# Inverting 32-row blocks of the gated DeltaNet: substitution over 16 rows and a first level by small TensorE products

## The chip, the cores and the metric

The kernel runs on the 8 cores of one Trainium2 chip. The sequence has 1024 tokens. Each core computes the outputs of 128 of them and receives a window that ends with its own tokens, with zeros ahead; it repeats the keys, values and states of the earlier tokens for itself, and no core talks to another. All cores run the same program. The metric is the time on the device in microseconds (us) of the slowest core.

## The reference, cut to what matters

One layer of a decoder: RMS norm, one input projection, three groups of heads (stick-breaking attention, gated DeltaNet, HGRN2), an output projection and a SwiGLU part, all in f32. The change is in the DeltaNet. Per head and chunk it solves a unit lower triangular system:

```python
m = jnp.where(strict, jnp.einsum("bnhid,bnhjd->bnhij", k_beta, k) * decay, 0.0)
rhs = jnp.concatenate([v_beta, k_beta * jnp.exp(gc)[..., None]], axis=-1)
sol = lax.linalg.triangular_solve(m, rhs, left_side=True, lower=True, unit_diagonal=True)
```

The kernel uses chunks of 128 tokens and forms the inverse T of (I + m) for each, as 16 matrices of 128x128 per half of the sequence (4 chunks by 4 heads).

## The kernel before

The program goes through the sequence in two halves of 512 tokens, `th` 0 and 1. Each half is a list of products (`PRODUCTS`): the input projection in pieces named after what they make: AB (gates), K, V (DeltaNet), SK, SV, SBQ (attention), F, HI, HGQ (HGRN2). `product` issues one of them on TensorE, and takes a list of smaller steps that are put between its eight contraction steps: `(5, lambda: ...)` is issued after step 5. Every engine has its own program written out by hand, in order; semaphores tie them together, so an engine that waits holds all that stands behind it on that engine. f32 precision comes from splitting weights and activations into a high and a low part: ScalarE makes the high part (`split_high`, L612), GpSimd the low part (`split_low`, L484), and each step of a product has three matmuls (L1485 to L1487, or L1538 to L1540).

Weights pass through a ring of 4 places (`ring_load`, L306, L309), issued by SyncE (SP). A place is loaded again when its last product is done (`dense_done`). SP's program is one queue: `for kind, h, what in (...)` issues all ring loads whose place is free by product `(kind, h)`, and then the named step: the decays, the blocks, or the inverses.

T is made so, once per half:

- `scaled_keys` puts m transposed into `mt`. `store_blocks` and `load_blocks` send the 32x32 diagonal blocks through DRAM, so that each of the 64 (16 matrices, 4 blocks) lies in one partition, in `s_m`; GpSimd writes unit matrices into `s_t`.
- `substitute` on VectorE (L1115, L1116) does forward substitution in all 64 partitions at once: 31 steps of two instructions, of (31-i)(i+1) elements for step i, each waiting for the one before it. It runs in two pieces in the first half (steps 0 to 3, one `stage_values`, the rest) and in three in the second, with `stick_left` of the attention behind step 16.
- `turned_inverses` on ScalarE (L722) waits for the whole substitution (`sub`) and writes the transposed copy.
- `store_inverses` (L341, L343) and `load_inverses` (L351, L354) on SP send both through DRAM into `t64` (rows) and `tt` (transposed): 3 and 4 DMAs.
- `level_32` and `level_64` on TensorE, with `level_x32`, `level_y32`, `level_x64`, `level_y64` on VectorE, join the 32-row blocks into 64 and 128 rows. In the first half they stand in the products K(1,0) and K(1,1), in the second in HI(1,1) and Q(1,0). bank 6 and 7 of PSUM hold their results.
- `key_state`, `residual`, `new_value`, `new_state` then run the recurrence over the chunks.

Beside this, VectorE runs `forgets` (L1182 to L1195, scans for HGRN2) behind the substitution; it waits for ScalarE's `forget_logs` (L731 to L737), which stand behind the eviction of F(th,1) and the weight splits that belong to it. In the second half the attention goes through `scores` (L1684, TensorE), `sticks` (L764, L766, ScalarE), `stick_left` (L1210, VectorE), `attend` (L517, GpSimd), `turn_weights` (L1695, TensorE), `weights` (L771, ScalarE) and `weigh` (L1705, TensorE), head by head. After the inverses of the first half SP issues `gains` (L385): 12 small loads that repeat a row over all partitions.

## Time and profile before

| what | value |
|---|---|
| time, median of 3 runs | 545.84 us (544.56 to 554.8) |
| profiled execution, span of the slowest core (core 2) | 545.6 us |
| spans of the 8 cores | 524.0 to 545.6 us |
| TensorE matmuls, weight loads, busy | 3017 and 3017; 84% and 71% |
| VectorE, ScalarE, GpSimd busy | 65%, 47%, 37% |
| substitution: L1115 and L1116, 62 instructions each | 36.3 and 31.2 us |
| instruction packets by DMA (queue q8) | 24, 0.39 MB |

The profiled execution's time is its span and what lies around it; the median of the runs is 0.2 us above the span. Busy time is that of the engine's own instructions; an engine can be busy and still not set the end. The timeline of an engine gives each instruction with its start in us from the span's start, its duration, its line in the kernel, the tiles it writes and reads, and in brackets how long the engine stood idle before it and what released it. "issue" as releaser means that the profile shows nothing that the engine waited for. PEclk is the granted clock of TensorE, 1.00 for 2.4 GHz and 0.50 for 1.2.

### The profile page before, as it was taken

The numbers are of one execution on the slowest core, as the hardware profiler recorded it, in microseconds if no ns is written. First come the engines' busy times: TensorE is split into PE (matmuls) and PEld (weight loads), VectorE is DVE, ScalarE is ACT, GpSimd is POOL, SyncE is SP. The second block draws the span as 40 slices with busy tenths as digits, with TensorE's granted clock in tenths as the row PEclk, the third lists the DMA queues.
The fourth block names the chain that finished last, engine by engine and source line by source line (L and its number), as shares of the span: only waits on it lengthen the run. The fifth ranks groups of instructions, "written<-read, shape, count | busy, mean of one in ns | idle before, by whom it ended". The sixth has DMA issues, their size and how long they took to land.

```text
span 545.6 us, 7788 instructions; the slowest of 8 cores (524.0 to 545.6 us)
## 1 busy us (share of the span) xinstructions
PE 456.0 (84%) x3017; PEld 386.6 (71%) x3017; DVE 352.8 (65%) x566; ACT 257.7 (47%) x441; POOL 203.8 (37%) x129
## 2 busy tenths in 40 slices
PE   1796959999757497879989769899999897988894
PEld 1685848898636376758877557799774786987883
DVE  1687976599962277596599946526475884446552
ACT  4586374534333052374532264243534774466552
POOL 7163627376103033345272331105000534654663
PEclk9997998999968789898999877979999899999999
DMA  8832531425025211412443151039999999999701
GB/s 203 231 110 41 111 120 40 96 62 152 1 57 112 60 41 45 141 44 79 97 97 117 38 106 44 2 80 250 351 254 293 313 259 312 287 289 312 279 2 38
DMA packets 83172, 75.94 MB, mean 139 GB/s; under 512 B 15856, under 2 KB 76864, under 8 KB 82880
## 3 DMA queue, kind: packets, MB, share of 16 engines
q1 hardware_dynamic: 83136, 75.45, 49.9%
q8 instruction: 24, 0.39, 0.3%
q14 instruction: 12, 0.10, 0.1%
HBM read 73.33 MB, written 2.11 MB: 138 GB/s over the span
## 4 chain that ended last, share of the span: by engine, by line
PE 35%; DVE 29%; DMA 12%; issue 10%; ACT 7%; SPq 3%; POOL 3%; POOLq 1%; DVEq 0%; ACTq 0%
DVE area L1070 8%; DVE area L1115 5%; DMA ring_plain<-in_w_down 5%; DVE pages L1116 5%; PE banks L1485 3%; PE banks L1851 3%; PE banks L1852 2%; DMA pages<-in_w_down 2%; PE banks L1853 2%; PE banks L1486 2%; PE banks L1487 2%; DMA pages<-decay_rows 2%; DVE area L1068 2%; SPq L309 2%; PE banks L1837 2%
## 5 line engine op out<-in xcount | busy, mean ns | idle before, releaser
L484 POOL TENSOR_TENSOR ring_l<-ring_plain,ring_h 128x1024 fp32r<-128x1024 f32 x32 | 80.3, 2516 | 160.1 <-ACT ring_h L612 160.1
L1485 PE MATMUL banks<-act_h,ring_h 128*128 128x512 f32 (+1 forms) x200 | 85.5, 427 | 9.5 <-ACT area L649 9.5
L1486 PE MATMUL banks<-act_l,ring_h 128*128 128x512 f32 (+1 forms) x200 | 80.4, 402 | 0.0
L1487 PE MATMUL banks<-act_h,ring_l 128*128 128x512 f32 (+1 forms) x200 | 80.2, 401 | 0.0
L1070 DVE SCALAR_TENSOR_TENSOR area<-area 128x512 f32<-128x512 f32 (+1 forms) x60 | 71.4, 1189 | 2.1
L1485 PEld LDWEIGHTS banks<-act_h,ring_h 128*128 128x128 f32 x200 | 40.3, 202 | 19.0 <-ACT area L649 10.0
L1487 PEld LDWEIGHTS banks<-act_h,ring_l 128*128 128x128 f32 x200 | 40.0, 200 | 8.5
L1486 PEld LDWEIGHTS banks<-act_l,ring_h 128*128 128x128 f32 x200 | 40.5, 203 | 6.5
L1538 PE MATMUL banks<-ring_h,act_h 128*128 128x256 f32 x128 | 39.3, 307 | 2.6 <-ACT area L657 2.6
L612 ACT ACTIVATE ring_h<-ring_plain 128x1024 fp32r<-128x1024 f32 x32 | 33.6, 1053 | 11.6 <-DMA ring_plain<-in_w_in 11.6
L1115 DVE TENSOR_TENSOR area<-pages 64x31 f32<-64x31 f32 (+15 forms) x62 | 36.3, 585 | 2.0
L1540 PE MATMUL banks<-ring_h,act_l 128*128 128x256 f32 x128 | 37.5, 293 | 0.0
L1539 PE MATMUL banks<-ring_l,act_h 128*128 128x256 f32 x128 | 37.4, 292 | 0.0
L713 ACT ACTIVATE area<-area 128x512 f32<-128x512 f32 (+1 forms) x20 | 11.4, 568 | 50.7 <-DVE area L1070 50.6
L1116 DVE TENSOR_TENSOR pages<-pages,area 64x31 f32<-64x31 f32 (+15 forms) x62 | 31.2, 503 | 2.1
L1538 PEld LDWEIGHTS banks<-ring_h,act_h 128*128 128x128 f32 x128 | 25.8, 201 | 5.5 <-ACT area L657 3.0
L1851 PE MATMUL banks<-pages_rounded 128*128 128x256 f32 x96 | 28.2, 294 | 0.0
L1852 PE MATMUL banks<-pages_rounded 128*128 128x256 f32 x96 | 27.9, 290 | 0.0
L1068 DVE TENSOR_SCALAR area<-area 128x512 f32<-128x512 f32 (+1 forms) x20 | 12.3, 616 | 21.0 <-ACT area L630 19.1
L1539 PEld LDWEIGHTS banks<-ring_l,act_h 128*128 128x128 f32 x128 | 25.8, 201 | 0.1
L1540 PEld LDWEIGHTS banks<-ring_h,act_l 128*128 128x128 f32 x128 | 25.8, 201 | 0.0
L523 DVE TENSOR_TENSOR pages_rounded<-pages,pages_rounded 128x2048 fp32r<-128x2048 f32 x6 | 13.7, 2291 | 16.6 <-ACT pages_rounded L806 16.5
(339 smaller groups left out, 1173.6 us busy)
## 6 DMA issues: line engine op xcount, KB each, us to landing
ring_plain<-in_w_in SPq DMA_DIRECT2D x46, 512.0 KB, 4.9
ring_plain<-in_w_down SPq DMA_DIRECT2D x6, 1024.0 KB, 12.9
pages<-in_w_up SPq DMA_DIRECT2D x5, 1024.0 KB, 16.6
act_plain<-in_w_gate SPq DMA_DIRECT2D x5, 1024.0 KB, 13.6
pages<-in_x SPq DMA_DIRECT2D x8, 512.0 KB, 10.0
act_plain<-in_w_out SPq DMA_DIRECT2D x2, 2048.0 KB, 17.4
pages<-in_w_gate SPq DMA_DIRECT2D x3, 1024.0 KB, 15.2
ring_plain<-in_w_gate SPq DMA_DIRECT2D x3, 1024.0 KB, 14.0
```

The source lines that it names most:

```text
L484: signal(e.tensor_tensor(whole_, ring_plain[:, 1, r % NR], ring_h[:, r % NR].bitcast(F32), ALU.subtract), "ring_low")
L1070: ins = e.scalar_tensor_tensor(out=dst, in0=raw[:, n % 2, tap:tap + width], scalar=cw[:, tap, ch:ch + 1], in1=dst, op0=ALU.mult, op1=ALU.add)
L1115: settle(e, e.tensor_tensor(tmp, column, row, ALU.mult), "dve_own")
L1116: ins = e.tensor_tensor(below, below, tmp, ALU.subtract)
L1485: e.matmul(to[:, cols], wh[:, k, :], act_h[:, half, k, cols], start=(k == 0), stop=False, skip_group_check=True)
L1486: e.matmul(to[:, cols], wh[:, k, :], act_l[:, half, k, cols], start=False, stop=False, skip_group_check=True)
L1487: mm = e.matmul(to[:, cols], wl[:, k, :], act_h[:, half, k, cols], start=False, stop=(k == KT - 1), skip_group_check=True)
L1538: e.matmul(part, act_h[:, th, k, cols], wh, start=(k == 0), stop=False)
L1539: e.matmul(part, act_h[:, th, k, cols], wl, start=False, stop=False)
L1540: mm = e.matmul(part, act_l[:, th, k, cols], wh, start=False, stop=(k == KT - 1))
L1851: e.matmul(dst, xh, wh, start=start, stop=False, skip_group_check=True)
L1852: e.matmul(dst, xl, wh, start=False, stop=False, skip_group_check=True)
```

## The change

The substitution stops at 16 rows. `substitute` handles the two 16x16 diagonal blocks of each 32x32 block in one instruction (`both_blocks`), so it has 15 steps of 2(15-i)(i+1) elements. A new level makes 32-row inverses out of them on TensorE after they have come back through DRAM: `level_16` part 0 multiplies the blocks of `mt` by the first 16 columns of the block inverses, `level_x16` (VectorE) keeps the lower rows with the mask `low_rows`, part 1 makes both products, `level_y16` (VectorE) subtracts the one into `t64`, `turned_16` (ScalarE) writes the negated other into `tt`. `load_inverses` loads a fourth block of rows. In the second half the inverses are moved in SP's list from F(1,1) to SV(1,1), ahead of the ring loads whose places F(1,0) and F(1,1) set free; and the substitution is not split any more.

```diff
+    S = B // 2
...
+        def solved(b, cols):
+            first = (b % 2) * B
+            return t64[b * B:(b + 1) * B, :, first + cols.start:first + cols.stop]
+        def both_blocks(v, first, *dims):
+            return bass.AP(v.tensor, v.offset + first, [[v.ap[0][0], NM * NB], [S * B + S, 2], *dims])
...
-            for b, dst in enumerate((t64[0:B, :, 0:B], t64[B:2 * B, :, B:2 * B], t64[2 * B:3 * B, :, 0:B])):
-                e.dma_start(dst, t_dram[th][:, b].rearrange("m r c -> r m c")).then_inc(sem("inv_loaded"), 16)
+            for b in range(NB):
+                e.dma_start(solved(b, slice(0, B)), t_dram[th][:, b].rearrange("m r c -> r m c")).then_inc(sem("inv_loaded"), 16)
...
-                for kind, h, what in (("K", 2, "store decays"), ("K", 3, "load decays"), ("V", 2, "blocks"), ("F", 1, "inverses"), ("HI", 1, "")):
+                inverses_after = ("SV", 1) if th else ("F", 1)
+                for kind, h, what in (("K", 2, "store decays"), ("K", 3, "load decays"), ("V", 2, "blocks"), (*inverses_after, "inverses"), ("HI", 1, "")):
...
+        def turned_16(e, th):
+            e.wait_ge(sem("level16_done"), 2 * th + 2)
+            for b in range(NB):
+                rows = slice(b * B, b * B + S)
+                ins = e.activation(tt[rows, :, b * B + S:(b + 1) * B], bank(6)[rows, 0:NM * S].rearrange("p (m c) -> p m c", c=S), ACT.Copy, scale=-1.0)
+            signal(ins, "level16_t")
...
             unit_splits(e, ("AB", 1, 0))
+            turned_16(e, 0)
             unit_act(e, ("K", 1, 0))
...
             weights(e, 3)
+            turned_16(e, 1)
             unit_act(e, ("HI", 1, 0))
...
-                rows, cols = B - 1 - i, i + 1
+                rows, cols = S - 1 - i, i + 1
...
+                column = both_blocks(s_m[th], i * B + i + 1, [1, rows], [0, cols])
+                row = both_blocks(s_t[th], i * B, [0, rows], [1, cols])
+                below = both_blocks(s_t[th], (i + 1) * B, [B, rows], [1, cols])
...
+        def level_x16(e, th):
+            e.wait_ge(sem("level16_done"), 2 * th + 1)
+            signal(e.tensor_scalar(x16, bank(6)[:, 0:NM * S].rearrange("p (m c) -> p m c", c=S), low_rows, None, ALU.mult), "level16")
+        def level_y16(e, th):
+            e.wait_ge(sem("level16_done"), 2 * th + 2)
+            for b in range(NB - 1):
+                v = solved(b, slice(0, S))
+                ins = e.tensor_tensor(v, v, bank(7)[b * B:(b + 1) * B, 0:NM * S].rearrange("p (m c) -> p m c", c=S), ALU.subtract)
+            signal(ins, "level16")
...
-            substitute(e, 1, 4, 17)
+            substitute(e, 1, 4, S - 1)
             stick_left(e, 0)
-            substitute(e, 1, 17, B - 1)
             stick_left(e, 1)
             forgets(e, 1)
+            level_x16(e, 1)
+            level_y16(e, 1)
             stick_left(e, 2)
...
+        def level_16(e, th, part):
+            blocks_ = [slice(b * B, (b + 1) * B) for b in range(NB)]
+            if part == 0:
+                e.wait_ge(sem("inv_loaded"), 16 * 2 * NB * (th + 1))
+                e.wait_ge(sem("mt"), DNH * (th + 1))
+                for m in range(NM):
+                    for b, own_ in enumerate(blocks_):
+                        mm = e.matmul(bank(6)[own_, m * S:(m + 1) * S], mt[own_, m, own_], solved(b, slice(0, S))[:, m, :], start=True, stop=True)
+                signal(mm, "level16_done")
+            else:
+                e.wait_ge(sem("level16"), 2 * th + 1)
+                for m in range(NM):
+                    for b, own_ in enumerate(blocks_):
+                        cols = slice(m * S, (m + 1) * S)
+                        if b < NB - 1:
+                            e.matmul(bank(7)[own_, cols], tt[own_, m, own_], x16[own_, m, :], start=True, stop=True)
+                        mm = e.matmul(bank(6)[b * B:b * B + S, cols], x16[own_, m, :], tt[own_, m, b * B + S:(b + 1) * B], start=True, stop=True)
+                signal(mm, "level16_done")
...
-                e.wait_ge(sem("inv_loaded"), 16 * (3 + NB) * (th + 1))
-                e.wait_ge(sem("mt"), DNH * (th + 1))
+                e.wait_ge(sem("level16"), 2 * th + 2)
+                e.wait_ge(sem("level16_t"), th + 1)
...
-            product(e, ("K", 1, 0), (4, lambda: forget_turn(e, 0, 0)), (5, lambda: level_32(e, 0, 0)))
+            product(e, ("K", 1, 0), (0, lambda: level_16(e, 0, 0)), (2, lambda: level_16(e, 0, 1)), (4, lambda: forget_turn(e, 0, 0)), (5, lambda: level_32(e, 0, 0)))
...
-            product(e, ("HI", 1, 0), (1, lambda: turn_weights(e, 2)), (2, lambda: scores(e, 2)), (4, lambda: turn_weights(e, 3)),
+            product(e, ("HI", 1, 0), (0, lambda: level_16(e, 1, 0)), (1, lambda: turn_weights(e, 2)), (2, lambda: level_16(e, 1, 1)), (2, lambda: scores(e, 2)), (4, lambda: turn_weights(e, 3)),
```

In the first half `level_x16` and `level_y16` stand behind `forgets` and ahead of `level_x32` on VectorE. Three places show how the instructions move. Line numbers are those of each kernel; the changed one is some 12 to 40 lines longer.

SyncE, second half, before: L306 and L309 are ring loads, `blocks_t` and `blocks_tt` the inverses in DRAM.

```order
L309 DMA ring_plain<-in_w_in 128x4x256 [waits dense_done] x2
L309 DMA ring_plain<-in_w_in 128x8x128 [waits dense_done]
L341 DMA blocks_t<-pages 64x1024 [waits sub]
L343 DMA blocks_tt<-pages 64x1024 [waits sub_t]
L351 DMA area<-blocks_t 32x16x32 [waits vn_done,zeroed,inv_stored]
L351 DMA area<-blocks_t 32x16x32 x2
L354 DMA pages<-blocks_tt 32x16x32 x4
L309 DMA ring_plain<-in_w_in 128x8x128 [waits dense_done] x3
```

SyncE, the same place now (L318 and L321 are the ring loads):

```order
L321 DMA ring_plain<-in_w_in 128x4x256 [waits dense_done]
L353 DMA blocks_t<-pages 64x1024 [waits sub]
L355 DMA blocks_tt<-pages 64x1024 [waits sub_t]
L363 DMA area<-blocks_t 32x16x32 [waits vn_done,zeroed,inv_stored]
L363 DMA area<-blocks_t 32x16x32 x3
L366 DMA pages<-blocks_tt 32x16x32 x4
L321 DMA ring_plain<-in_w_in 128x4x256 [waits dense_done]
L321 DMA ring_plain<-in_w_in 128x8x128 [waits dense_done] x4
```

One load of 128x4x256 (the second half of the weights of HI) and one of 128x8x128 (those of Q(1,0)) now stand behind the inverses, whose second store waits for ScalarE's transposed copy.

ScalarE, from the transposed copy of the first half (L722) to the eviction of K(1,0), before:

```order
L722 ACTIVATE pages<-pages 64x32x32 [waits sub]
L649 ACTIVATE area<-banks 128x512 [waits dense_done]
L620 ACTIVATE area<-banks 16x512 [waits dense_done]
L744 ACT_TABLE_LOAD
L744 ACTIVATE area<-area 128x512 [waits f_end] x2
L612 ACTIVATE ring_h<-ring_plain 128x1024 [waits dense_done,ring_loaded2]
L612 ACTIVATE ring_h<-ring_plain 128x1024 [waits dense_done,ring_loaded3]
L626 ACTIVATE area<-area 128x3 [waits conv_done,dense_done]
L630 ACTIVATE area<-banks 128x512
```

and now (L735 is the transposed copy, L625 a split, L741 `turned_16`):

```order
L735 ACTIVATE pages<-pages 64x32x32 [waits sub]
L662 ACTIVATE area<-banks 128x512 [waits dense_done]
L633 ACTIVATE area<-banks 16x512 [waits dense_done]
L764 ACT_TABLE_LOAD
L764 ACTIVATE area<-area 128x512 [waits f_end] x2
L625 ACTIVATE ring_h<-ring_plain 128x1024 [waits dense_done,ring_loaded2]
L625 ACTIVATE ring_h<-ring_plain 128x1024 [waits dense_done,ring_loaded3]
L741 ACTIVATE pages<-banks 16x16x16 [waits level16_done]
L741 ACTIVATE pages<-banks 16x16x16 x3
L639 ACTIVATE area<-area 128x3 [waits conv_done,dense_done]
L643 ACTIVATE area<-banks 128x512
```

`turned_16` stands behind two splits that wait for ring loads, and ahead of the eviction of K(1,0).

TensorE, HI(1,0) in the second half, before: L1538 to L1540 are the product, L1695 `turn_weights`, L1684 `scores`.

```order
L1540 MATMUL banks<-ring_h,act_l 128x256
L1695 MATMUL banks<-area,act_plain 128x128 [waits att_t,att]
L1695 MATMUL banks<-area,act_plain 128x128 x3
L1538 MATMUL banks<-ring_h,act_h 128x256 [waits ring_low]
L1539 MATMUL banks<-ring_l,act_h 128x256
L1540 MATMUL banks<-ring_h,act_l 128x256
L1538 MATMUL banks<-ring_h,act_h 128x256
L1539 MATMUL banks<-ring_l,act_h 128x256
L1540 MATMUL banks<-ring_h,act_l 128x256
L1684 MATMUL banks<-pages,act_plain 128x512 [waits v_tm,take,taken,own_T]
L1686 MATMUL banks<-late_b,ident_b 128x128
L1684 MATMUL banks<-pages,act_plain 128x512
```

and now, the same piece behind `turn_weights` (L1752; L1576 to L1578 are the product; L1630 and L1631 go on for all 16 matrices):

```order
L1752 MATMUL banks<-area,act_plain 128x128 [waits att_t,att]
L1752 MATMUL banks<-area,act_plain 128x128 x3
L1576 MATMUL banks<-ring_h,act_h 128x256 [waits ring_low]
L1577 MATMUL banks<-ring_l,act_h 128x256
L1578 MATMUL banks<-ring_h,act_l 128x256
L1576 MATMUL banks<-ring_h,act_h 128x256
L1577 MATMUL banks<-ring_l,act_h 128x256
L1578 MATMUL banks<-ring_h,act_l 128x256
L1630 MATMUL banks<-area,pages 32x16 [waits level16]
L1631 MATMUL banks<-pages,area 16x16
L1630 MATMUL banks<-area,pages 32x16
L1631 MATMUL banks<-pages,area 16x16
```

The second part of `level_16` stands between the product's step 2 and `scores`, and waits for VectorE's `level_x16`.

## Rows read from the trace of the kernel before

**Rows 1.** Timeline, VectorE, first half: start, us, engine line operation
```profile
125.25 0.28 DVE L1115 TENSOR_TENSOR area<-pages 64x135 f32<-64x135 f32 x1
...
128.50 2.46 DVE L1116 TENSOR_TENSOR pages<-pages,area 64x207 f32<-64x207 f32 x1
```

**Rows 2.** Timeline, ScalarE, first half; in brackets the idle time ahead
```profile
139.95 1.05 ACT L612 ACTIVATE ring_h<-ring_plain 128x1024 fp32r<-128x1024 f32 x1
...
154.38 1.96 ACT L722 ACTIVATE pages<-pages 64x1024 f32<-64x1024 f32 x1 [13.38 <-DVE pages L1116]
...
170.67 1.06 ACT L612 ACTIVATE ring_h<-ring_plain 128x1024 fp32r<-128x1024 f32 x1 [10.49 <-DMA ring_plain<-in_w_in]
```

**Rows 3.** Timeline, TensorE, first half
```profile
156.81 0.80 PE L1485 MATMUL banks<-act_h,ring_h 128*128 128x512 f32 x1 [9.50 <-ACT area L649]
...
166.73 1.20 PE L1585 MATMUL banks<-area,pages 32*32 32x32 f32 x64 [3.08 <-DMA pages<-blocks_tt]
...
189.80 0.90 PE L1607 MATMUL banks<-pages,area 64*64 64x64 f32 x6 [7.34 <-issue]
```

**Rows 4.** Waits of TensorE, core 6, then core 7: us, times, longest
```profile
PE banks L1607 <- issue: 10.0, 1, 10.0
...
PE banks L1607 <- issue: 0.4, 1, 0.4
```

**Rows 5.** Timeline, SyncE's issues of DMA, first half
```profile
156.36 0.45 SPq L343 DMA_DIRECT2D blocks_tt<-pages  x1
...
159.25 1.40 SPq L351 DMA_DIRECT2D area<-blocks_t  x3
...
163.62 1.67 SPq L309 DMA_DIRECT2D ring_plain<-in_w_in  x2
...
171.36 7.38 SPq L385 DMA_DIRECT2D area<-in_hg_gain  x4
```

**Rows 6.** Groups by form, TensorE, 166 to 183: count, busy us, mean ns
```profile
L1585 PE MATMUL banks<-area,pages 32*32 32x32 f32 x64 | 1.2, 192 | 3.1 <-DMA pages<-blocks_tt 3.1
...
L1594 PE MATMUL banks<-pages,area 32*32 32x32 f32 x64 | 1.2, 192 | 0.0
...
L1591 PE MATMUL banks<-area,pages 32*32 32x32 f32 x32 | 1.2, 192 | 0.0
```

**Rows 7.** DMA: gains (median to landing, 150 to 200); instruction packet, 187 to 188
```profile
area<-in_hg_gain SPq DMA_DIRECT2D x4, 32.0 KB, 14.7
...
q8 instruction: 1, 0.02, 6.2%
```

**Rows 8.** Windows: us; PE, PEld, DVE, ACT, POOL busy; PEclk; DMA
```profile
168.00:170.00 2.00, 2.00 (x5) 1.61 (x6) 1.36 (x2) 0.00 (x0) 0.00 (x0) 0.50 0.98 231
...
296.00:298.00 2.00, 2.00 (x10) 1.66 (x9) 1.83 (x6) 0.00 (x0) 0.00 (x0) 1.00 0.49 160
```

**Rows 9.** Timeline, TensorE, second half
```profile
304.12 0.82 PE L1695 MATMUL banks<-area,act_plain 128*128 128x128 f32 x4 [3.00 <-POOL act_plain L517]
...
324.99 1.11 PE L1695 MATMUL banks<-area,act_plain 128*128 128x128 f32 x4 [2.27 <-POOL act_plain L517]
...
327.31 1.22 PE L1684 MATMUL banks<-pages,act_plain 64*128 64x512 f32 x1
```

**Rows 10.** Timeline, ScalarE, second half
```profile
317.93 1.94 ACT L722 ACTIVATE pages<-pages 64x1024 f32<-64x1024 f32 x1 [5.36 <-DVE pages L1116]
...
320.40 1.05 ACT L612 ACTIVATE ring_h<-ring_plain 128x1024 fp32r<-128x1024 f32 x1
```

**Rows 11.** Timeline, VectorE, second half
```profile
290.86 0.28 DVE L1115 TENSOR_TENSOR area<-pages 64x135 f32<-64x135 f32 x1
...
327.00 0.56 DVE L1182 SCALAR_TENSOR_TENSOR area<-area 128x384 f32<-128x384 f32 x1 [6.22 <-ACT area L737]
...
333.52 1.23 DVE L1210 TENSOR_TENSOR_SCAN area<-act_plain,area 128x512 f32<-128x512 f32 x1
```

**Rows 12.** DMA issues, 320 to 340: KB each, median us to landing
```profile
ring_plain<-in_w_in SPq DMA_DIRECT2D x1, 512.0 KB, 4.0
```

More of the change, by code:

```diff
@@ L185, in trunk_program @@
         x32 = xx[:, 0:NM // 2, :].rearrange("p m c -> p (m c)").rearrange("p (m c) -> p m c", c=B)
+        x16 = xx[:, NM // 2:3 * NM // 4, :].rearrange("p m c -> p (m c)").rearrange("p (m c) -> p m c", c=S)
         skT = shaped(sk_page, (2, 2, HALF))
@@ L242, in trunk_program @@
         hb_end, hb_dec, zero_col = carve(2), carve(2), carve(1)
+        low_rows = carve(1)
         banks = [ctx.enter_context(nc.psum_tensor(f"banks{i}", [P, 2, HALF], F32)) for i in range(4)]
@@ L1248, in _ @@
             e.memset(zero_col, 0.0)
+            e.wait_ge(sem("consts"), CONSTS_FIRST)
+            settle(e, e.tensor_reduce(low_rows, ident.rearrange("p (b z r) -> p b z r", z=2, r=S)[:, :, 1, :], mybir.AxisListType.XY, ALU.add), "dve_own")
             norm_scaled(e, 0)
@@ L1287, in _ @@
             stage_values(e, 0, 3)
-            substitute(e, 0, 4, B - 1)
+            substitute(e, 0, 4, S - 1)
             forgets(e, 0)
+            level_x16(e, 0)
+            level_y16(e, 0)
             level_x32(e, 0)
```

7 lines of the change are left out of this document (2 added, 5 removed).

## The prediction

> **What bounds the kernel now.** The table of the profile says that TensorE is busy 84% of the span, but the change touches two short stretches, so I read those: the timeline of each engine there, then what ends each wait. Times are those of core 2, the slowest.
>
> First half. VectorE substitutes; after the fourth staging of values it starts again at 125.25 and ends just before 154.38 [rows 1, 2]. ScalarE stands 13.38 us before its transposed copy at 154.38 [rows 2], and behind that copy stands the eviction of HI, for which TensorE waits 9.50 us before K(1,0) at 156.81 [rows 3]. The inverses go out to DRAM and back, and TensorE waits again, 3.08 us, before level_32 at 166.73. Later it waits 7.34 us for nothing but its own instructions, inside level_64 at 189.80 [rows 3]; on core 6 this is 10.0, on core 7 it is 0.4 [rows 4].
>
> Second half. TensorE waits 3.00 us at 304.12 and 2.27 at 324.99 for weights of attention that stand behind the substitution [rows 9]; ScalarE waits 5.36 us for it before 317.93 [rows 10].
>
> **The change part by part, first half.** The substitution goes from 31 steps to 15 per half, two 16-row blocks at a time, so a step never has more than 128 elements per partition. From 125.25 on, 22 instructions are left where there were 54. A 135-element one takes 0.28 us [rows 1], about 0.32 with its gap, so 22 take at most 7.0. Three instructions of GpSimd fall into this stretch, and each still holds one of VectorE's for some 2.1 us (2.46 at 128.50, for 207 elements, where 135 take 0.28 [rows 1]): 6.3. End: 138.6. ScalarE could start its copy at 154.38-13.38 = 141.0, so VectorE is no longer last; the copy ends at 142.96 and HI is evicted in time. The 9.50 us go: K(1,0) starts at 147.3.
>
> What is late next is the way through DRAM. From the second store to the first load 2.9 us pass (156.36 to 159.25), from there to level_32 7.5 (159.25 to 166.73) [rows 3, 5]. With the eighth load (a third of 1.40 us, 0.5) the inverses are there at 143.0+2.9+7.5+0.5 = 153.9. Now level_16 needs them after one step of K(1,0), at 148.0: 5.9 us of waiting.
>
> level_16 costs 64 products in its first part and 112 in its second. The trace shows two matmuls for each of these f32 products (32 of L1585 in the code, x64 in the trace), so 128 and 224 matmuls, with as many weight loads. 64 of L1585 take 1.2 us, 96 of L1591 and L1594 together also 1.2 [rows 6]; without the last one's 0.19 that is 16 and 11 ns from start to start. By 11 ns, of the row with the same mixture of operands, the parts take 1.6 and 2.7 us; by 16 they take 2.2 and 3.8. I take 11.
>
> The Trainium skill states in TensorE: Matmul & The Clock Gate, section "Wait — 56ns, not 53.3ns?", that small matmuls never start less than about 25 ns apart. By that rule the parts would take 3.2 and 5.6 us, and with only the second part of the second half on the path the time would be 3 us longer than my forecast. The rows here stand against it, with 11 and 16 ns [rows 6].
>
> TensorE then does two steps of K at half clock (5 matmuls in 2 us at 0.50, 10 at 1.00 [rows 8], so 1.3 us per step of three, or 0.7), the second part, two steps, a transpose and a step: level_32 at 163.1 if it is never short of instructions. ScalarE's four copies (turned_16, 256 elements each, an estimate of 0.3 us from the 1.05 of 1024 elements at 139.95 [rows 2]) stand behind two splits, which wait for weights asked for behind the inverses. Before, the first came 7.0 us after 163.62 (170.67) [rows 2, 5], the second an estimated 2.2 later; now they are asked for at 150.8, so the splits end at 161.1 and the copies at 162.4: just hidden, with 0.7 us to spare. The three small VectorE instructions lie beside steps of K. Gain: 166.7-163.1 = 3.6, and 1.8 for three steps at full clock: 5.4 us.
>
> Against that stands instruction supply. 6034 matmuls and weight loads come in 24 packets (profile table), some 250 each. The packet TensorE lacked came at 187 [rows 7], when the transfers of the gains ended (the last four issued from 171.36, 14.7 us to landing [rows 5, 7]). The gains are now issued 12.9 us earlier, so they land until 173 or so, and level_16 adds 704 instructions, 2.8 packets, in the middle of them: the packet that before was missing late in level_64 is now missing near the end of level_16. I let it come at 170.5 (between 161, as the first of the gains, and 174, as the last). Then: tail 0.6, four steps and the transpose at half clock 4.4, level_32 at 175.5; 15.7 us of unchanged work lead to the place where before it resumed at 189.8: 191.2. Back come 1.8 (level_32 to level_64 at full clock) and 2.6 (the half clock behind the old stall). First half: +1.4-4.4 = -3.0. Ends: -12.7 with no stall at all (5.4+7.3), +5 with a packet at 178.
>
> **Second half.** VectorE starts at 290.86 [rows 11], has the same 22 instructions and ends by 297.9. The 3.00 us at 304.12 go, and some 1.9 of half clock behind them. Scores, then ScalarE's chain of sticks and weights, are now what holds the transposed copy: it could have started at 317.93-5.36 = 312.6, so now at 307.7, done 309.6.
>
> Here the change moves the stores and loads of the inverses ahead of a weight load in SP's queue: the second half of HI's weights, whose place was free before 304.12, is asked for only behind them. Its time: 309.6+2.9+4.4+0.5 = 317.4 [rows 5], landed 4.0 us later [rows 12], 321.4. Everything waits for that in order: ScalarE's split, which was at 320.40 [rows 10]; its logs behind it; VectorE's forgets, which began at 327.00 and ended at 333.5 [rows 11]; and behind the forgets the new level_x16. So all come 1.0 us later than before though the substitution ended 20 earlier, and x16 is there at 334.5+0.5 = 335.0. TensorE's second part of level_16 waits for it and ends at 337.7, and scores(2), queued right behind, started at 327.31 before [rows 9]: +10.4. TensorE was at half clock around there; it gets full speed back relatively sooner, an estimate of 1.8 from [rows 8] (bounds 0 and 3). Behind scores(2) stand sticks(2), and for level_32 turned_16; both find time before TensorE's steps. Net +8.6; bounds +5 (weights landing earlier) and +12. What follows, down to the feed-forward part, is shifted one to one, since its loads are released by the same steps. The reduction for low_rows hides behind the first load of x.
>
> Sum: 545.6 span, 0.2 beside it to the median 545.84: 545.8-3.0+8.6 = 551.4, so 551.
>
> **The rivals.**
> - Supply never short: the packets come before they are needed, first half -12.7: 545.8-12.7+8.6 = 542. For it: core 7 lost 0.4 [rows 4]. Against: the gains now collide with more small matmuls.
> - The gain passes through: no stall, and the late weight load does no harm (it lands with the split not last). Then x16 follows the copy at 309.6 through the eviction, split, logs and forgets (0.6+1.0+5.6+6.5+0.5), 323.8, scores(2) at 326: -4 with the clock. 545.8-12.7-4 = 529. Against: it is a matter of program order on SP, ScalarE, GpSimd and VectorE.
> - Slower: instruction supply becomes TensorE's bound in both halves. 704 instructions are wanted in 4 us, while a packet of 250 alone takes 1 us of a DMA engine (6.2% of 16 engines' us [rows 7]) and stands behind the transfers in flight. First half +5 (as core 6's 10.0 grows), second 8.6 and 3 to 4 more in level_16: 563. It decides from packets that come after 176 in the first half. The 16 ns per matmul would add 1.1.
>
> **How the numbers follow.** Forecast 0.50 (own range 545 to 558), supply never short 0.20, gain passes 0.10, slower rival 0.20. This kernel's measurement tells about 2% from no change, so the borders are 534.9 and 556.8. Faster: the third case and 0.02 of the second, 0.12. Slower: 0.18 of the last and 0.07 of the forecast's upper edge, 0.25. Same: 0.63. Range 536 to 562.
>
> **What would show it.** Right: the first wait of TensorE before K(1,0) gone; about 6 us of waiting for the inverses before level_16; an issue wait inside or right behind level_16; in the second half a weight load behind the inverses, ScalarE's split waiting for it some 10 us, and TensorE waiting some 8 us for x16. Wrong: scores(2) no later relative to K(1,0) than before, or no issue wait on any slow core.

## The result, and the profile after

The changed kernel is slower: a ratio of 1.0337 to the kernel before, 95% interval 1.0248 to 1.0426. Its median is 565.88 us (564.0 to 574.05, 4 runs) beside 545.54 us (4 runs). The forecast was 551 with a range of 536 to 562; the time lies above it. Some executions, of either kernel, are a few per cent longer with a lower granted clock on one half of the cores: the ratios leave them out, the medians in us do not, so the two can differ.

| profiled execution | before | after |
|---|---|---|
| time of the execution; span of the slowest core | 545.8; 545.6 (core 2) | 567.62; 565.9 (core 5) |
| spans of the 8 cores | 524.0 to 545.6 | 545.8 to 565.9 |
| TensorE matmuls and weight loads, each | 3017 | 3721 |
| instruction packets (q8) | 24 | 29 |
| VectorE busy | 65% | 58% |

To see in which half the time went, I cut each core's span at two instructions of its VectorE timeline: the first of the substitution in the first half, and the first in the second half. The "first stretch" lies between them, the "second stretch" from there to the end. These cuts serve all runs below.

| us | first stretch, median of 8 cores | of the slowest core | second stretch, median | of the slowest core |
|---|---|---|---|---|
| before | 161.5 | 163.6 | 260.8 | 265.9 |
| after | 163.6 | 173.9 | 277.1 | 277.1 |

On the slowest core the first stretch costs 10.3 us and the second 11.2; the work ahead is 1.2 shorter (114.9 against 116.1): 20.3, the difference of the spans. Core 2 of before, on which the forecast rests, has a second stretch 5 us above the median of its cores; by the medians the second stretch costs 16.3 and the first 2.1. The slowest core of after, in turn, is the one with the longest first stretch.

**First half, core 5.** The timeline of VectorE:

```profile
123.98 0.26 DVE L1137 TENSOR_TENSOR area<-pages 64x110 f32<-64x110 f32 x1
...
127.72 2.35 DVE L1137 TENSOR_TENSOR area<-pages 64x110 f32<-64x110 f32 x1
130.11 2.36 DVE L1138 TENSOR_TENSOR pages<-pages,area 64x110 f32<-64x110 f32 x1
132.51 2.47 DVE L1137 TENSOR_TENSOR area<-pages 64x96 f32<-64x96 f32 x1
...
136.53 0.18 DVE L1138 TENSOR_TENSOR pages<-pages,area 64x30 f32<-64x30 f32 x1
```

From the restart after the fourth staging (125.25 before, [rows 1]) to the end it is 12.7 us where it was 29. Three instructions take 2.35 to 2.47 us instead of 0.25 to 0.28, while GpSimd makes three low parts (127.52 to 134.87), as forecast. The timeline of ScalarE:

```profile
139.69 2.13 ACT L735 ACTIVATE pages<-pages 64x1024 f32<-64x1024 f32 x1
...
155.56 1.06 ACT L625 ACTIVATE ring_h<-ring_plain 128x1024 fp32r<-128x1024 f32 x1 [6.03 <-DMA ring_plain<-in_w_in]
157.25 1.06 ACT L625 ACTIVATE ring_h<-ring_plain 128x1024 fp32r<-128x1024 f32 x1 [0.63 <-DMA ring_plain<-in_w_in]
180.93 1.54 ACT L741 ACTIVATE pages<-banks 16x256 f32<-16x256 f32 x4 [22.63 <-PE banks L1631]
```

The 13.38 us of [rows 2] are gone: L735 follows without a wait. `turned_16` was ready at 158.3 and then stood 22.63 us, for TensorE. The timeline of TensorE, and the timeline of SyncE's issues beneath it:

```profile
146.28 0.40 PE L1523 MATMUL banks<-act_h,ring_h 128*128 128x512 f32 x1
...
154.05 1.90 PE L1622 MATMUL banks<-area,pages 32*32 32x16 f32 x128 [6.92 <-DMA pages<-blocks_tt]
...
160.07 0.25 PE L1630 MATMUL banks<-area,pages 32*32 32x16 f32 x3 [0.93 <-issue]
...
179.70 0.18 PE L1631 MATMUL banks<-pages,area 32*16 32x16 f32 x1 [17.96 <-issue]
...
184.89 1.20 PE L1642 MATMUL banks<-area,pages 32*32 32x32 f32 x64
```

```profile
149.31 1.11 SPq L321 DMA_DIRECT2D ring_plain<-in_w_in  x2
150.46 5.01 SPq L397 DMA_DIRECT2D area<-in_sb_gain  x4
155.51 1.85 SPq L397 DMA_DIRECT2D area<-in_dn_gain  x4
157.41 2.56 SPq L397 DMA_DIRECT2D area<-in_hg_gain  x4
```

The wait of 9.50 us ahead of K(1,0) [rows 3] is gone, and 6.92 us of waiting for the inverses have come. Then comes what no line of the code shows: inside the second part of `level_16` TensorE stops at 161.7 and goes on at 179.70, for nothing but its own next instructions. The gains are issued from 150.46 on. The DMA view, their median us to landing (146 to 200), then the packets that arrived in 176 to 178:

```profile
area<-in_dn_gain SPq DMA_DIRECT2D x4, 64.0 KB, 12.4
area<-in_sb_gain SPq DMA_DIRECT2D x4, 32.0 KB, 7.6
area<-in_hg_gain SPq DMA_DIRECT2D x4, 32.0 KB, 16.7
...
q8 instruction: 1, 0.02, 2.9%
```

The last gains land some 17 us after 157.4 to 160, so at 174 to 177; the missing packet arrives between 176 and 178, and TensorE goes on at 179.70. The waits of TensorE on the eight cores, of core 5 and core 0, the longest and the shortest:

```profile
PE banks L1631 <- issue: 19.4, 2, 18.0
...
PE banks L1631 <- issue: 5.1, 2, 3.3
```

The longest single one is 3.3 to 18.0 us (median of the eight 10.2), where before it was 0 to 10.0 (median 3.6; [rows 4] has two of them).

**Second half, core 5.** Everything here stands 9.04 us later than before, measured where VectorE restarts (299.90 for 290.86 [rows 11]). The timelines of SyncE, ScalarE, VectorE and TensorE:

```profile
318.72 0.45 SPq L355 DMA_DIRECT2D blocks_tt<-pages  x1
321.58 1.92 SPq L363 DMA_DIRECT2D area<-blocks_t  x4
323.55 2.07 SPq L366 DMA_DIRECT2D pages<-blocks_tt  x4
325.66 1.66 SPq L321 DMA_DIRECT2D ring_plain<-in_w_in  x3
```

```profile
316.68 2.02 ACT L735 ACTIVATE pages<-pages 64x1024 f32<-64x1024 f32 x1
...
330.20 1.06 ACT L625 ACTIVATE ring_h<-ring_plain 128x1024 fp32r<-128x1024 f32 x1 [10.87 <-DMA ring_plain<-in_w_in]
```

```profile
336.81 0.56 DVE L1215 SCALAR_TENSOR_TENSOR area<-area 128x384 f32<-128x384 f32 x1 [18.95 <-ACT area L757]
...
343.19 0.48 DVE L1149 TENSOR_SCALAR area<-banks,area 128x256 f32<-128x256 f32 x1
```

```profile
327.41 1.90 PE L1622 MATMUL banks<-area,pages 32*32 32x16 f32 x128 [4.50 <-DMA pages<-blocks_tt]
334.77 1.11 PE L1752 MATMUL banks<-area,act_plain 128*128 128x128 f32 x4 [3.89 <-POOL act_plain L530]
343.72 0.26 PE L1630 MATMUL banks<-area,pages 32*32 32x16 f32 x3 [6.55 <-DVE area L1149]
...
348.13 2.07 PE L1741 MATMUL banks<-pages,act_plain 64*128 64x512 f32 x2
```

One chain: the weight load behind the inverses is asked for at 325.66, ScalarE's split waits 10.87 us for it, the logs follow, VectorE's forgets begin at 336.81 after 18.95 us of nothing, x16 (L1149) stands behind them, TensorE waits 6.55 for x16, and scores(2) stands behind that at 348.13. The load is not needed by level_16 at all. The wait of 4.50 us for the inverses ahead of part 0 (327.41) is not in the forecast; here it costs nothing, as x16 comes later anyway.

### The profile page after: what moved, and what is told of

Read it like the earlier page. It is cut to its first block, busy times and chain, and to the rows that moved or that the text cites. A ratio compares the mean times of both kernels' runs of the same rounds, so it can differ in the third digit from the quotient of the medians.

```text
span 565.9 us, 9152 instructions; the slowest of 8 cores (545.8 to 565.9 us)
## 1 busy us (share of the span) xinstructions
PE 463.8 (82%) x3721; PEld 394.6 (70%) x3721; DVE 326.7 (58%) x511; ACT 261.5 (46%) x449; POOL 203.9 (36%) x129
## 4 chain that ended last, share of the span: by engine, by line
PE 43%; DVE 19%; DMA 12%; ACT 10%; issue 9%; SPq 4%; POOL 2%; POOLq 1%; DVEq 0%; ACTq 0%
DVE area L1092 7%; DMA ring_plain<-in_w_down 4%; PE banks L1523 4%; PE banks L1524 4%; PE banks L1525 4%; PE banks L1908 3%; PE banks L1909 3%; PE banks L1910 2%; DMA pages<-in_w_down 2%; PE banks L1741 2%; DMA pages<-decay_rows 2%; SPq L321 2%; PE banks L1894 2%; PE banks L1693 2%; PE banks L1684 1%
## 5 line engine op out<-in xcount | busy, mean ns | idle before, releaser
L1523 PE MATMUL banks<-act_h,ring_h 128*128 128x512 f32 (+1 forms) x200 | 84.0, 420 | 0.0
L1524 PE MATMUL banks<-act_l,ring_h 128*128 128x512 f32 (+1 forms) x200 | 79.0, 395 | 0.0
L1525 PE MATMUL banks<-act_h,ring_l 128*128 128x512 f32 (+1 forms) x200 | 78.9, 394 | 0.0
L625 ACT ACTIVATE ring_h<-ring_plain 128x1024 fp32r<-128x1024 f32 x32 | 33.7, 1054 | 18.2 <-DMA ring_plain<-in_w_in 18.2
L1576 PE MATMUL banks<-ring_h,act_h 128*128 128x256 f32 x128 | 40.1, 313 | 0.2 <-POOL ring_l L497 0.2
L1578 PE MATMUL banks<-ring_h,act_l 128*128 128x256 f32 x128 | 37.9, 296 | 0.0
L1576 PEld LDWEIGHTS banks<-ring_h,act_h 128*128 128x128 f32 x128 | 26.3, 206 | 2.9 <-issue 2.3
L1578 PEld LDWEIGHTS banks<-ring_h,act_l 128*128 128x128 f32 x128 | 26.2, 205 | 0.0
L1090 DVE TENSOR_SCALAR area<-area 128x512 f32<-128x512 f32 (+1 forms) x20 | 12.3, 616 | 20.3 <-ACT area L643 18.3
L530 POOL TENSOR_TENSOR act_plain<-act_plain,area 128x512 f32<-128x512 f32 x8 | 8.7, 1087 | 42.5 <-DVE area L1243 41.2
L536 POOL TENSOR_TENSOR ring_l<-ring_plain,act_l 128x2048 fp32r<-128x2048 f32 x3 | 16.7, 5570 | 19.2 <-ACT act_l L826 19.2
L1630 PEld LDWEIGHTS banks<-area,pages 32*32 32x32 f32 x192 | 5.6, 136 | 25.5 <-issue 18.7
## 6 DMA issues: line engine op xcount, KB each, us to landing
pages<-in_x SPq DMA_DIRECT2D x8, 512.0 KB, 10.2
```

The lines of the kernel that those rows point to most:

```text
L536: signal(e.tensor_tensor(low, raw_page, HIGH_PAGES[c % 2][q].bitcast(F32), ALU.subtract), name)
L625: signal(e.activation(ring_h[:, r % NR], ring_plain[:, 1, r % NR], ACT.Copy), "ring_high")
L1523: e.matmul(to[:, cols], wh[:, k, :], act_h[:, half, k, cols], start=(k == 0), stop=False, skip_group_check=True)
L1524: e.matmul(to[:, cols], wh[:, k, :], act_l[:, half, k, cols], start=False, stop=False, skip_group_check=True)
L1525: mm = e.matmul(to[:, cols], wl[:, k, :], act_h[:, half, k, cols], start=False, stop=(k == KT - 1), skip_group_check=True)
L1576: e.matmul(part, act_h[:, th, k, cols], wh, start=(k == 0), stop=False)
```

## The experiments

Theory A: the packets of TensorE's instructions come late because the gains' transfers are in flight. Theory B: in the second half HI's second weight load, now behind the inverses, acts on TensorE through split, logs, forgets and x16. The rivals: small matmuls cost this by themselves; the waits for the inverses are what hurts. All ratios are to the kernel before on the same chip. The stretches are of one execution for each kernel, medians of its eight cores; where the gains stand in the first half, the cores differ by 10 to 16 us in the first stretch, so a difference of 2 or 3 us there says little.

### The gains in the second half (gains_late)

```diff
                     if what == "load decays":
                         load_decays(e, th)
+                        if th:
+                            gains(e)
...
-                if th == 0:
-                    gains(e)
```

> The changed kernel with the 12 loads of the gains issued behind the decays of the second half instead of behind the inverses of the first. Theory A (packets of TensorE's instructions stand behind the gains' transfers): the wait for instructions in level_16's second part, 18.0 us on core 5 and 5.1 to 19.4 on the others, falls below 3 us on every core, level_32 starts some 10 us earlier on core 5, and the time falls from 565.9 to 549 to 555. Rival (704 more instructions are too many whatever else moves): the wait stays at 5 to 19 us and the time within 3 us of 566. Theory B (second half) is untouched: ScalarE's split still waits about 10.9 us for HI's second weight load, and TensorE some 6.5 for level_x16.

Ratio 1.022 (1.0167 to 1.0273); first stretch 156.3 us (median) for 163.6, second 276.3, unchanged. The timeline of TensorE, core 5:

```profile
147.97 1.90 PE L1622 MATMUL banks<-area,pages 32*32 32x16 f32 x128 [4.08 <-DMA pages<-blocks_tt]
...
154.51 0.25 PE L1630 MATMUL banks<-area,pages 32*32 32x16 f32 x3 [1.45 <-issue]
...
158.51 0.18 PE L1631 MATMUL banks<-pages,area 32*16 32x16 f32 x1 [2.34 <-issue]
...
164.60 1.22 PE L1642 MATMUL banks<-area,pages 32*32 32x32 f32 x64
```

On every core the longest wait for instructions is now 1.8 to 2.7 us, where it was 3.3 to 18.0 (the 5.1 to 19.4 above are sums over both halves). Theory A holds. What is left is new: with the DMA engines nearly idle (a share of 0.00 to 0.02 from 152.6 to 159.6) a packet still costs 1.5 and 2.3 us, both within part 1, which so takes from 152.66 to 159.7, 7 us.

### The inverses behind F(1,1) again (inv_after_f)

```diff
-                inverses_after = ("SV", 1) if th else ("F", 1)
+                inverses_after = ("F", 1)
```

> The changed kernel with the inverses of the second half back behind F(1,1) in SyncE's list, so that HI's second weight load is asked for as soon as its place is free. Theory B: ScalarE's wait of 10.87 us for that load goes, forgets end some 8 us earlier, and TensorE's 6.55 us before level_16's second part go with half a dozen us behind them; time from 566 to 556 to 560. Rival: the inverses are not there for level_16 then, TensorE waits for them instead (over 8 us where it now waits 4.5), and the time is 564 or more. The first half's wait for instructions stays as in the changed kernel.

Ratio 1.0194 (1.0158 to 1.023); second stretch 267.1 for 277.1, first 164.0, unchanged. VectorE, core 7:

```profile
318.71 0.56 DVE L1215 SCALAR_TENSOR_TENSOR area<-area 128x384 f32<-128x384 f32 x1 [7.94 <-ACT area L757]
...
325.23 0.48 DVE L1149 TENSOR_SCALAR area<-banks,area 128x256 f32<-128x256 f32 x1
```

TensorE waits for x16 no longer. The rival's wait appears as well (7.4 us for the inverses, for 4.5), but costs less than what went: the second stretch is 10 us shorter, and the whole time by the ratios some 8, in the 6 to 10 expected.

### The gains moved in the kernel before (before_gains_late)

The edit of gains_late in the kernel before.

> The kernel before with the gains moved in the same way. Theory A: its wait for instructions (L1607, 7.3 us on core 2, 0 to 10.0 on the others) goes on all cores, and the time falls by 3 to 7 us, to 539 to 543. Rival (the packets are late for another reason): the waits stay, and the time is within 1.5 us of before.

Ratio 0.9821 (0.9793 to 0.9849), 532.62 us beside 543.0: no core has a wait for instructions left, and the first stretch is 154.6 for 161.5. Theory A holds for the kernel before too, and the gain was larger than the 3 to 7 us expected.

### 176 small products more in the kernel before (before_filler, filler_gains_late)

```diff
+        def filler(e):
+            e.wait_ge(sem("mt"), DNH)
+            for m in range(NM):
+                for b in range(NB):
+                    own_ = slice(b * B, (b + 1) * B)
+                    for z in range(2 + (b < NB - 1)):
+                        mm = e.matmul(bank(6)[own_, m * 16:(m + 1) * 16], ident[own_, own_], ident[own_, 0:16], start=True, stop=True)
+            signal(mm, "filler")
...
-            product(e, ("K", 1, 0), (4, lambda: forget_turn(e, 0, 0)), (5, lambda: level_32(e, 0, 0)))
+            product(e, ("K", 1, 0), (2, lambda: filler(e)), (4, lambda: forget_turn(e, 0, 0)), (5, lambda: level_32(e, 0, 0)))
```

`level_32` of the first half waits for `filler`. The second kernel has the gains moved as well.

> The kernel before with 176 more small f32 products (352 matmuls and as many weight loads, as level_16 has in one half) in K(1,0) behind step 2; they read constants and their results are never used. Theory A: the packet that was missing late in level_64 is missing in or behind the filler, as it has to pass the gains: an issue wait of 8 to 18 us near 165 to 180 on the slow cores, of which 7 were there already, and 553 to 562 in all. Rival (small matmuls cost only their own time): 352 by 11 to 16 ns and a few us of half clock, 549 to 551. If only TensorE's own spacing of 25 ns mattered, the filler would last 8.8 us.

> The kernel before with the 176 small products of the run with the filler and with the gains issued in the second half. From the start of the first half's substitution to that of the second (median over the cores) it was 161.5 us before, 154.6 with the gains late, 172.4 with the filler. If small matmuls cost their own 4 to 5 us and two waits of 2 us for a packet, with half clock around them, this is 161 to 164, and 10 us of the filler's price were the gains. Rival (the packets are short by themselves, the gains only happen to be there): 168 or more.

| first stretch, median us | gains in place | gains late |
|---|---|---|
| no filler | 161.5 | 154.6 |
| filler | 172.4 | 160.5 |

The whole time of the first, 551.44 us (1.0233, 1.0131 to 1.0334), fell between the two expectations, just above the rival's; it does not tell them apart. The four stretches do: the filler alone costs 5.9, the gains alone 6.9, both together 17.8. So neither part is to blame alone. That this is 5.0 more than the sum is not shown: the cores of the run with both go from 163.3 to 179.1. The waits point the same way. Those of the first kernel, core 1, of which L1583 is the filler and L1605 level_32's second part:

```profile
PE banks L1605 <- issue: 10.3, 1, 10.3
...
PE banks L1583 <- issue: 2.4, 1, 2.4
```

Its waits for instructions add up to 3.5 to 16.6 us per core (median 12.0), where before has 0 to 10.0 (median 3.6). The second kernel has one wait of 1.3 to 2.7 us per core; it stands at 0.9925 (0.9877 to 0.9974), and its 160.5 is just under the 161 to 164 expected.

### Both edits (both), and level_16 left out (no16)

> The changed kernel with both edits: gains behind the decays of the second half, inverses of the second half behind F(1,1). In numbers against the kernel before on the same chip: the one alone stood at 1.022, the other at 1.019, the changed kernel at 1.034. If the two causes are in different halves and add up, this stands at 1.000 to 1.012, 543 to 550 us where before takes 543. Rival (behind each stands another wait of the same length): 1.015 or more. It stays above the kernel before with the gains moved (0.982) in either case, as TensorE still waits for the inverses in both halves and runs short of instructions in level_16.

> As the run with both edits, but without level_16, level_x16, level_y16 and turned_16, so that the 32-row blocks are not completed: the substitution is short and nothing takes the place of its second half. It prices level_16 with all its waits. From the traces: first half 4.1 us of waiting for inverses, 1.9 for part 0, 7 for part 1 with its waits for instructions, and some 1.5 of half clock; second half 7.4, 1.9 and 5.1. So 25 to 29 us below the run with both edits, about 516 to 520 us. Rival (level_32 then waits for the inverses instead, and other chains set the pace): 10 us below at most.

`both` stands at 1.0006 (0.9963 to 1.0049): the two causes add up, and only bring the kernel back to before. `no16` leaves level_16 out, so its 32-row blocks are not completed; it is there for the price alone, at 0.9438 (0.9402 to 0.9475).

| median us | first stretch | second stretch |
|---|---|---|
| before with the gains late | 154.6 | 259.2 |
| without level_16 | 143.1 | 250.0 |
| both edits | 155.2 | 267.2 |

The short substitution is worth 11.5 and 9.2 us. level_16, where the change puts it, costs 12.1 and 17.2, where the traces' sums were 14.5 and 14.4; in the whole time it is 31 us (541.81 to 510.72), more than the 25 to 29 expected. The gain was real and was given back on TensorE: with the gains late in both, the changed kernel with both edits is still 1.9% slower than before (1.0006 to 0.9821).

### level_16 in pieces and later (spread1, spread2, spread3)

```diff
-            product(e, ("K", 1, 0), (0, lambda: level_16(e, 0, 0)), (2, lambda: level_16(e, 0, 1)), (4, lambda: forget_turn(e, 0, 0)), (5, lambda: level_32(e, 0, 0)))
+            product(e, ("K", 1, 0), (3, lambda: level_16(e, 0, 0)), (4, lambda: forget_turn(e, 0, 0)), (5, lambda: level_16(e, 0, 1, 0)), (6, lambda: level_16(e, 0, 1, 1)), (7, lambda: level_16(e, 0, 1, 2)))
...
-            product(e, ("HI", 1, 0), (0, lambda: level_16(e, 1, 0)), (1, lambda: turn_weights(e, 2)), (2, lambda: level_16(e, 1, 1)), (2, lambda: scores(e, 2)), (4, lambda: turn_weights(e, 3)),
+            product(e, ("HI", 1, 0), (1, lambda: turn_weights(e, 2)), (2, lambda: scores(e, 2)), (4, lambda: turn_weights(e, 3)), (5, lambda: level_16(e, 1, 0)),
```

The fourth argument is a quarter of the matrices. What stands behind moves along: `level_32`, `level_64` and in the second half `level_y16`, `level_x32` on VectorE and `turned_16` on ScalarE.

> As the run with both edits, and in the first half level_16's part 0 behind step 3 of K(1,0) instead of 0, and its part 1 in four pieces of 4 matrices, each behind another step of the products, with level_32 and level_64 2 to 3 steps later. If the waits for instructions come from asking for 448 small instructions in a row, faster than packets come, they fall from some 5 us to under 2, and the wait for inverses from 4.1 to 2; 5 to 7 us below the run with both edits. Rival (a packet costs its 2.3 us wherever it is asked for): the waits for instructions stay at 4 to 5 us in all, and the time falls by 2 us or less.

> As spread1, and the same in the second half: part 0 behind step 5 of HI(1,0), behind scores(2), part 1 in four pieces in HI(1,1), level_32 and level_64 6 to 8 steps later. The 7.4 us of waiting for inverses go (some 6 us of scores and products lie ahead of them now), and scores(2) no longer waits for level_16: 7 to 10 us below spread1. Rival (key_state of the second half then comes late, TensorE waits there): 3 us or less below, with a new wait of VectorE's new_state or level_64 in Q(1,1). If all goes as expected, spread2 is at 0.97 to 0.985 of before, at or below the kernel before with the gains moved.

> As spread2, with the first half's level_16 put later still: part 0 behind step 6 of K(1,0), the four pieces of part 1 in K(1,1), level_32 and level_64 6 steps later, new_value and state_update of chunk 0 some 4 steps later. If the wait for inverses (3.2 us, median, in spread2) and the half clock behind it are what level_16 still costs in the first half, 3 to 6 us below spread2's 0.9735 of before: 0.963 to 0.968. Rival (the recurrence then sets the pace: key_state or new_value waits for VectorE): no better than spread2, with a wait of 3 us or more before new_value(0) or state_update(0).

| | ratio (95%) | first stretch | second stretch |
|---|---|---|---|
| both | 1.0006 (0.9963 to 1.0049) | 155.2 | 267.2 |
| spread1 | 0.9959 (0.9923 to 0.9995) | 153.6 | 267.3 |
| spread2 | 0.9735 (0.9693 to 0.9777) | 155.2 | 251.3 |
| spread3 | 0.9588 (0.9496 to 0.9679) | 152.7 | 251.5 |

In the first half pieces did not bring 5 to 7 us, but 1.6, which is within what the same program shows from run to run (spread1 and spread2 do not differ there: 153.6 and 155.2). The time is as the rival had it, but its reason is not: the waits fell as expected, those for instructions from 3.1 to 1.2 us per core in the first half and those for the inverses from 5.2 to 2.9 (medians), and most of that did not reach the time; where the rest went is open. In the second half the later place brought 16 us of the stretch and 14 of the whole time (540.81 to 527.03), more than the 7 to 10 expected, and level_16 costs nearly nothing there (251.3 against 250.0): behind scores(2) nothing of the attention waits for it, and TensorE no longer waits for the inverses. spread3 is the fastest: 525.03 us beside 544.47, below the 0.963 to 0.968 expected. By its ratio it is 1.5% below spread2, by its median 2 us (527.03), by its stretches 2.3; the size of that last step stays open. The waits of TensorE in spread3, core 0:

```profile
PE banks L1622 <- DMA pages<-blocks_tt: 2.1, 1, 2.1
...
PE banks L1763 <- issue: 0.2, 1, 0.2
```

No core has a wait for instructions above 1.0 us.

### x16 ahead of forgets (x16_first)

```diff
-            forgets(e, 1)
             level_x16(e, 1)
             level_y16(e, 1)
+            forgets(e, 1)
```

> The changed kernel as it is, with level_x16 and level_y16 of the second half ahead of forgets on VectorE and nothing moved on SyncE. Theory B says that the late weight load reaches TensorE through ScalarE's split and logs, VectorE's forgets, and level_x16 behind them. Then TensorE's 6.55 us before level_16's second part go, though ScalarE's split still waits some 10 us, and the way from the second half's substitution to the end (277.1 us, median) falls to 268 to 272. Rival (the late load acts on TensorE by another way, the weights of HI's second half themselves): it stays at 274 or more.

Second stretch 269.4 for 277.1; ratio 1.0166 (1.0074 to 1.0258). ScalarE, VectorE and TensorE, core 1:

```profile
325.11 1.06 ACT L625 ACTIVATE ring_h<-ring_plain 128x1024 fp32r<-128x1024 f32 x1 [11.78 <-DMA ring_plain<-in_w_in]
```

```profile
325.69 0.48 DVE L1149 TENSOR_SCALAR area<-banks,area 128x256 f32<-128x256 f32 x1 [13.82 <-PE banks L1622]
```

```profile
332.03 0.26 PE L1630 MATMUL banks<-area,pages 32*32 32x16 f32 x3
```

The split still waits 11.78 us, and TensorE does not wait for x16: of the 10 us that the weight load costs, 7.7 went through the queue of VectorE, as theory B says. The rest has not been taken apart.

### Pieces with the gains in the old place (spread2_gains_back)

The kernel of spread2 with `gains` behind the inverses of the first half again.

> As spread2, but with the gains where the changed kernel has them, in the first half behind the inverses. Theory A does not care how the small instructions are spread: a packet asked for while the gains are in flight comes when they end. So TensorE waits 5 to 18 us for instructions again, the way from one substitution to the next is 160 to 166 us (155.2 in spread2), and the time is 0.985 to 1.0 of before. Rival (pieces of 28 products leave time enough for a packet to be fetched ahead): no wait above 3 us and the time of spread2.

Ratio 0.9817 (0.967 to 0.9964), first stretch 164.8 for 155.2, second 251.3. TensorE's longest wait for instructions is 5.3 to 13.8 us on the eight cores: pieces do not help against the gains. The time is a little under the range expected.

## Why the prediction was wrong, step by step

| step | forecast | measured |
|---|---|---|
| substitution, restart to end | 13.35 us | 12.7 |
| K(1,0) starts (in the time of before) | 147.3 | 147.55 (146.28+1.27) |
| wait for the inverses | 5.9 | 6.92 |
| level_16 part 0 | 1.6 | 1.90 |
| level_16 part 1, waits included, gains away | 2.7 | 7 |
| level_32 starts, without any stall (gains_late, median of the cores, in the time of before) | 163.1 | 168.1 |
| the missing packet lets TensorE go on | 170.5 | 180.97 (179.70+1.27); median of the cores 171.2 |
| level_32 starts | 175.5 | 186.16 (184.89+1.27); median of the cores 176.6 |
| given back from level_32 to the second half's substitution | 11.7 (7.3+1.8+2.6) | 9.1 (113.0 before, 103.9 now) |
| first stretch | -3.0 | +10.3 on the slowest core; median of the cores +2.1 |
| HI's weight load asked for; split starts (+9.04) | 326.4; 330.4 | 325.66; 330.20 |
| x16 there (+9.04) | 344.0 | 343.67 (343.19+0.48) |
| scores(2) | +10.4 | +11.8; median of the cores +12.9 |
| second stretch | +8.6 | +11.2; median of the cores +16.3 |

**The step that failed** is the term of the first half's instruction stall: its place and its cause were right, its size was not, on the core that sets the time. I let the packet come at 170.5, between 161 and 174, and on the slowest core TensorE went on at 180.97, 10.5 us later. On the eight cores it goes on at 167.4, 167.7, 168.7, 169.9, 172.5, 176.4, 179.1 and 181.0, each counted from VectorE's restart and put in the time of before. So 170.5 was right for a middle core, and the kernel's time is that of the slowest. The same holds for the stall's length. Part 1 was to end at 160.8 (153.9+1.6+2.6+2.7) with 0.6 of it behind the stall, so the stall was put at 170.5-160.2 = 10.3 us; the longest waits measured have a median of 10.2 and go up to 18.0. I took away the 7.3 us of a slow core of before, where the median of the eight is 3.6, and put in a middle core's stall. Why the packet comes so much later on one core than on another no run shows. The slower rival set its border at 176, which the slowest core crossed; its mechanism is what happened in the first half, and its +5 was too mild for that core. Its 563 is the nearest of the times that were stated.

Two smaller terms of the first half were wrong on every core, and only the runs with the gains away show them. Part 1 was put at 2.7 us and takes 7 (core 5 of gains_late), for two waits for packets in it. And TensorE was to be at full clock behind it, 2.3 us to level_32; the granted clock stays at 0.50, and it takes 5.0 (159.6 to 164.6). So without any stall of the gains the first half would not have gained the 5.4 us of the forecast: beside before with the gains late it is 1.7 us longer (156.3 for 154.6).

**The second half** was right as a mechanism, link by link, within 1 us up to x16. It was too small behind it. Part 1 took 4.4 us from 343.72 to 348.13 instead of 2.7, with a wait of 1.48 for a packet inside (no gains are in flight there). And the 1.8 us that full clock was to give back did not come. The windows of TensorE in which the clock rises again, before (scores(2) starts at 327.31) and after (348.13):

```profile
333.00:339.00 6.00, 6.00 (x45) 6.00 (x45) 3.74 (x5) 1.90 (x4) 2.19 (x2) 0.82 0.00 0
...
354.00:360.00 6.00, 6.00 (x39) 6.00 (x38) 2.52 (x3) 2.50 (x7) 2.18 (x2) 0.68 0.00 0
```

A granted clock of 0.82 and 0.68 over 6 us, with 0.50 in the 6 us ahead of each, puts full clock at about 335.2 and 357.8: 8 us behind the start of scores(2) before, and 10 in the changed kernel, so later and not sooner. From scores(2) to the end the changed kernel needs 3.4 us more by the medians; what else makes them up stays open. By the medians the second half was the larger miss, 7.7 us (16.3 for 8.6) beside 5.1 in the first. On the slowest core it is only 2.6, as the forecast was measured from core 2 of before, whose end is 5 us longer than the median's.

The substitution, the wait that goes and the wait for the inverses in the first half were right (5.9 forecast, 6.92 measured). The spacing of small matmuls was about right too: 128 of L1622 take 1.90 us, which without the last one's 0.21 is 13 ns from start to start; the slowest row of them, in the run with the filler and the gains late, has 80 of L1583 in 1.77 us, 20 ns. The Trainium skill's floor of about 25 ns (TensorE: Matmul & The Clock Gate, "Wait — 56ns, not 53.3ns?") is not what these rows show; here the measurement decides. The products of L1622 go in turn to four different 32x32 blocks, those of the filler two or three times to each, and no run has a row of them on one block alone. Counted by product, of two matmuls each, those of L1622 are 26 ns apart.

The rival "supply never short" is excluded in the place the change gives to level_16: part 1 runs short even with the gains away. "The gain passes through" needed both edits and a later place for level_16: with them it does, at 0.9588. Of these 4.1%, moving the gains alone gives the kernel before 1.8 (0.9821); some 2.4% are what the 16-row substitution brings with level_16 in its later place.

## What to carry to other kernels

Small matmuls were cheap here by the piece (13 ns) and dear by the supply of instructions (waits of 1.8 to 2.7 us in a row of them without other traffic, up to 18.0 with it): before putting some hundred of them in a row, look at what DMA traffic is in flight at that place, and move what nobody waits for (here 12 loads that are read at the end) elsewhere. When a step is moved in a queue written by hand, follow the loads that it is now ahead of to every engine's queue they reach, even where nothing in the moved step needs them. A new step that waits for a round trip through DRAM belongs as late as its reader allows, and not ahead of another chain's step on the same engine: of level_16's 17.2 us in the second half, placing gave 16 back. And where a stall differs from core to core, take the same kind of core for what goes and for what comes.

## What the runs showed of the hardware that was not expected

A packet of TensorE's instructions can be held up while the DMA engines are almost idle. The windows of the changed kernel during the long wait (us; busy of PE, PEld, DVE, ACT, POOL; clock; DMA share; GB/s):

```profile
162.00:166.00 4.00, 0.00 (x0) 0.00 (x0) 0.00 (x0) 0.00 (x0) 0.00 (x0) 0.50 0.10 30
166.00:170.00 4.00, 0.00 (x0) 0.00 (x0) 0.00 (x0) 0.00 (x0) 0.00 (x0) 0.50 0.11 35
170.00:174.00 4.00, 0.00 (x0) 0.00 (x0) 0.00 (x0) 0.00 (x0) 0.00 (x0) 0.50 0.09 23
174.00:178.00 4.00, 0.00 (x0) 0.00 (x0) 0.00 (x0) 0.00 (x0) 0.00 (x0) 0.50 0.07 19
```

None of these engines computes for 16 us, and the 16 DMA engines are 7 to 11% busy, which is the time of one or two of them. That the packet shares one engine with the gains would fit this; no view here shows which engine it takes, so it stays a guess.

Even with the gains away a row of 448 small instructions waits once or twice, 0.5 to 2.7 us each time (gains_late), and the kernel before with the gains away never does. The Trainium skill says in Runtime: NRT & Kernel Launch, section "Instruction fetch mechanics", that the stream is fetched in blocks of 256 instructions and that crossing a block is mostly hidden. The size agrees with the page of the profile (7442 matmuls and weight loads in 29 packets, 257 each). Hidden it is in the kernel before with the gains away, where no core waits for instructions at all, and not in these rows.
